# An MLA hybrid block on eight cores: rotary queries turned by VectorE on two places, and evictions placed between the exponentials

### What is the reference?

```python
def hybrid_layer(x, g_in, w_in, conv_w, q_norm_g, w_uq, kv_norm_g, w_ukv, w_out, cos, sin):
    proj = jnp.einsum('bsd,de->bse', rmsnorm(x, g_in), w_in)
    gB, gC, h, z_conv, c_q, c_kv, k_rope, z_attn = jnp.split(proj, PROJ_SPLITS, axis=-1)
    # (A) short gated convolution group
    y_conv = gB * causal_short_conv(gC * h, conv_w) * jax.nn.silu(z_conv)
    # (B) multi-head latent attention: 16 heads, 128 plain + 64 rotary dims
    q = jnp.einsum('bsr,re->bse', rmsnorm(c_q, q_norm_g), w_uq).reshape(b, s, 16, 192)
    q_nope, q_pe = q[..., :128], q[..., 128:]
    kv = jnp.einsum('bsr,re->bse', rmsnorm(c_kv, kv_norm_g), w_ukv).reshape(b, s, 16, 256)
    k_nope, v = kv[..., :128], kv[..., 128:]
    q_pe = apply_rope(q_pe, cos, sin)      # [x1*c - x2*s, x2*c + x1*s]
    k_pe = apply_rope(k_rope[:, :, None, :], cos, sin)
    attn = chunk_causal_attention(concat(q_nope, q_pe), concat(k_nope, k_pe), v)
    y = jnp.concatenate([y_conv, attn * jax.nn.silu(z_attn)], axis=-1)
    return x + jnp.einsum('bse,ed->bsd', y, w_out)     # then a final rmsnorm
# BATCH 2, SEQ 4096, D_MODEL 4096, Q_LORA 1024, KV_LORA 512, key mask by chunks of 64
```

### What does the change do?

On places 0 and 1 (`VROT`) VectorE turns the rotary queries, reading the product from PSUM: one multiplication by the cosines, four of 32 rows by the sines, and one addition. On places 2 and 3 GpSimd still turns them, and ScalarE evicts the product into two buffers in turn. In a step that follows more than two units, ScalarE evicts all but the last two of them between its two exponentials. VectorE does the evictions of a step ahead of the masks, and the gating behind them. Some attention buffers are cut from 512 columns to the widest block of their place; the number of residual buffers stays what it was.

```diff
...
 NT_IN = 88
 WARM = (0, 0, 0, 70)
 EARLY = 2
+VROT = (0, 1)
 NF = 6
 NXB = 3
 NWC = 16
...
         return self.sb(name, zone.take(int(np.prod(shape)) * (2 if dt == BF16 else 4)), shape, dt)
 
     def place_tiles(self):
+        self.VROT = self.place in VROT
         n, n2, eP, eT, nA, nB = self.n, self.n2, self.eP, self.eT, self.nA, self.nB
         sb, zsb, common = self.sb, self.zsb, self.common
         self.at = {}
...
         az = Zone((Z_R + 4 * KB, Z_R + 16 * KB), (0, Z_RB + 4 * n2), *z3_after)
         self.VH = [zsb(az, "VH%d" % i, [eT, 256], BF16) for i in range(2)]
         self.KC = [zsb(az, "KC%d" % i, [2, 512], BF16) for i in range(self.NKC)]
-        self.ACC = zsb(az, "ACC", [2, 512])
-        self.ls = zsb(az, "ls", [2, 512], F32R)
-        self.rl = zsb(az, "rl", [2, 512])
+        self.ACC = zsb(az, "ACC", [2, max(self.blocks)])
+        self.ls = zsb(az, "ls", [2, max(self.blocks)], F32R)
+        self.rl = zsb(az, "rl", [2, max(self.blocks)])
         self.NOC = 2 if self.s0 == 0 else 1
-        self.OC = [zsb(az, "OC%d" % i, [2, 512]) for i in range(self.NOC)]
-        self.raw = zsb(az, "raw", [512])
-        self.qt = zsb(az, "qt", [2, 512])
+        self.OC = [zsb(az, "OC%d" % i, [2, max(self.blocks)]) for i in range(self.NOC)]
+        self.raw = [] if self.VROT else [zsb(az, "raw%d" % i, [max(self.blocks)]) for i in range(2)]
+        self.qt = zsb(az, "qt", [2, max(self.blocks)])
         self.QN = [zsb(az, "QN%d" % i, [2, n], BF16) for i in range(2)]
         self.QR = [zsb(az, "QR%d" % i, [n], BF16) for i in range(2)]
-        self.PT = [zsb(az, "PT%d" % i, [2, 512], BF16) for i in range(4)]
+        self.PT = [zsb(az, "PT%d" % i, [2, max(self.blocks)], BF16) for i in range(4)]
         self.onesr = zsb(az, "onesr", [128], F32R)
         self.WQ = [sb("WQ%d" % i, Z_R + (16 + 8 * i) * KB, [8, 256 - 128 * i], BF16) for i in range(2)]
         self.WKV = [sb("WKV%d" % i, Z_R + (20 - 20 * i) * KB, [4, 512], BF16) for i in range(2)]
...
         self.jk = zsb(yz, "jk", [512], BF16)
         xbz = Zone((self.at["XA0"], self.at["gfin"]), *yz.left())
         self.XR = []
-        while len(self.XR) < (6 if nA == 560 else 8) and max([b - a for a, b in xbz.left()] + [0]) >= 2048:
+        while len(self.XR) < (6 if nA < 640 and self.s0 and self.NG == 3 else 8) and max([b - a for a, b in xbz.left()] + [0]) >= 2048:
             self.XR.append(zsb(xbz, "XR%d" % len(self.XR), [512]))
         self.NXR = len(self.XR)
         assert self.NXR >= 4
...
         self.last_q = [u for u in self.unit_order if u[0] == "r"][-1]
         self.WCE = max(1, int(NS * 0.85) // 64)
 
-    def r_before(self, p, g):
+    def r_nth(self, p, g):
+
+        return [u for u in self.first_units + self.unit_order if u[0] == "r"].index(("r", p, g))
+
+    def r_before(self, p, g, back):
 
         us = [u for u in self.first_units + self.unit_order if u[0] == "r"]
         i = us.index(("r", p, g))
-        return us[i - 1][1:] if i else None
+        return us[i - back][1:] if i >= back else None
 
     def last_of(self, kinds, p):
 
...
         pe.wait_ge(*V.of("ls", p))
         pe_mm(pe, C.psum[:, b_, 0:w], C.onesr[:, :], C.ls[:, u[2], 0:w], True, True).then_inc(*T(u))
         return
-    take(b_, (V if kind == "q" else A, u))
+    if kind == "r" and C.VROT:
+        take(b_, (V, ("turn", p, u[2])))
+    else:
+        take(b_, (V if kind == "q" else A, u))
     if kind in "qr":
         a, b = C.GRP[u[2]]
         i = "qr".index(kind)
...
     take(0, (A, ("exp", x, 0)))
     take(1, (A, ("exp", x, 0)))
     plain(0)
-    pe.wait_ge(*P.of("r", p, g))
+    pe.wait_ge(*(V if C.VROT else P).of("r", p, g))
     rotary(0).then_inc(*T(("qk", x, 0)))
     if len(ti) > 1:
         take(2, (A, ("exp", x, 1)))
...
 
     T, V, A, P = C.T, C.V, C.A, C.P
     kind, p = u[:2]
-    if kind == "q":
+    if kind == "q" or (kind == "r" and C.VROT):
         return
     b_ = C.bank_of[u]
     act.wait_ge(*T.of(*u))
...
             act.e.activation(out=C.rl[:, :, 0:w], in_=C.rl[:, :, 0:w], func=AF.Exp, scale=-1.0).then_inc(*A(("inv", p)))
     elif kind == "r":
         a, b = C.GRP[u[2]]
-        if C.r_before(p, u[2]) is not None:
-            act.wait_ge(*P.of("r", *C.r_before(p, u[2])))
-        act.e.activation(out=C.raw[:, 0:b - a], in_=C.cut(b_, u[2]), func=AF.Copy, scale=1.0).then_inc(*A(u))
+        if C.r_before(p, u[2], 2) is not None:
+            act.wait_ge(*P.of("r", *C.r_before(p, u[2], 2)))
+        act.e.activation(out=C.raw[C.r_nth(p, u[2]) % 2][:, 0:b - a], in_=C.cut(b_, u[2]), func=AF.Copy, scale=1.0).then_inc(*A(u))
     elif kind == "k":
         c = u[2]
         w = min(512 * c + 512, C.eP) - 512 * c
...
         w = C.blocks[g]
         if x >= 2:
             act.wait_ge(*T.of("pv", x - 2))
+        made = C.units_at[x - 1] if x else []
+        soon = max(0, len(made) - 2)
         for i, (j, off, m1) in enumerate(ti):
             act.wait_ge(*T.of("qk", x, i))
             if x >= 2 and i < len(C.step(x - 2)[2]):
                 act.wait_ge(*V.of("sum", x - 2, i))
             act.e.activation(out=C.PT[2 * (x % 2) + i][:, :, off:w], in_=C.psum[:, 2 * i:2 * i + 2, off:w], func=AF.Exp,
                              scale=ATTN_SCALE).then_inc(*A(("exp", x, i)))
-        if x > 0:
-            for u in C.units_at[x - 1]:
-                act_evict(C, act, u)
+            if i == 0:
+                for u in made[:soon]:
+                    act_evict(C, act, u)
+        for u in made[soon:]:
+            act_evict(C, act, u)
         gb = C.gb_of[x] - 1
         if first and gb >= 0:
             w = C.blocks[gb % C.NG]
...
 def dve_evict(C, dve, u):
 
 
-    if u[0] == "s" and u[2]:
-        dve_finish(C, dve, u[1])
+    T, V = C.T, C.V
+    if u[0] == "r" and C.VROT:
+        _, p, g = u
+        a, b = C.GRP[g]
+        w = b - a
+        ps = C.cut(C.bank_of[u], g)
+        dve.wait_ge(*T.of(*u))
+        if C.r_before(p, g, 1) is not None:
+            dve.wait_ge(*V.of("r", *C.r_before(p, g, 1)))
+        dve_tt(dve, C.qt[:, 0, 0:w], ps, C.CSQ[:, 0, a:b], ALU.mult).then_inc(*V())
+        for r in range(0, 128, 32):
+            o = r + 32 if r % 64 == 0 else r - 32
+            dve_tt(dve, C.qt[o:o + 32, 1, 0:w], ps[r:r + 32], C.CSQ[r:r + 32, 1, a:b], ALU.mult).then_inc(*V(("turn", p, g)))
+        dve.wait_ge(*V.of("turn", p, g))
+        if p >= 2:
+            x = C.last_x(p - 2, g)
+            dve.wait_ge(*T.of("qk", x, len(C.step(x)[2]) - 1))
+        dve_tt(dve, C.QR[p % 2][:, a:b], C.qt[:, 0, 0:w], C.qt[:, 1, 0:w], ALU.add).then_inc(*V(u))
     if u[0] != "q":
         return
-    T, V = C.T, C.V
     _, p, g, h = u
     a, b = C.GRP[g]
     dve.wait_ge(*T.of(*u))
...
     for x in range(C.NS):
         if x > 0:
             dve_sums(C, dve, x - 1)
+        made = C.units_at[x - 1] if x else []
+        for u in made:
+            dve_evict(C, dve, u)
         for i, off, m1 in C.masked(x):
             dve.wait_ge(*A.of("exp", x, i))
             dve.e.memset(C.PT[2 * (x % 2) + i][64:128, :, off:m1], 0.0).then_inc(*V(("ms", x, i)))
-        if x > 0:
-            for u in C.units_at[x - 1]:
-                dve_evict(C, dve, u)
+        for u in made:
+            if u[0] == "s" and u[2]:
+                dve_finish(C, dve, u[1])
     dve_sums(C, dve, C.NS - 1)
     for u in C.units_at[C.NS - 1]:
-        dve_evict(C, dve, u)
+        assert u[0] == "s"
+        if u[2]:
+            dve_finish(C, dve, u[1])
     dve_finish(C, dve, C.NGB - 1)
 
 
...
 
 
         kind, p = u[:2]
-        if kind == "r":
+        if kind == "r" and not C.VROT:
             a, b = C.GRP[u[2]]
             w = b - a
+            raw = C.raw[C.r_nth(p, u[2]) % 2]
             pool.wait_ge(*A.of(*u))
-            pool.e.tensor_tensor(out=C.qt[:, 0, 0:w], in0=C.raw[:, 0:w], in1=C.CSQ[:, 0, a:b], op=ALU.mult).then_inc(*C.P())
+            if C.r_before(p, u[2], 1) is not None:
+                pool.wait_ge(*C.P.of("r", *C.r_before(p, u[2], 1)))
+            pool.e.tensor_tensor(out=C.qt[:, 0, 0:w], in0=raw[:, 0:w], in1=C.CSQ[:, 0, a:b], op=ALU.mult).then_inc(*C.P())
             for r in range(0, 128, 32):
                 o = r + 32 if r % 64 == 0 else r - 32
                 pool.wait_ge(*C.P.now())
-                pool.e.tensor_tensor(out=C.qt[o:o + 32, 1, 0:w], in0=C.raw[r:r + 32, 0:w], in1=C.CSQ[r:r + 32, 1, a:b], op=ALU.mult).then_inc(*C.P())
+                pool.e.tensor_tensor(out=C.qt[o:o + 32, 1, 0:w], in0=raw[r:r + 32, 0:w], in1=C.CSQ[r:r + 32, 1, a:b], op=ALU.mult).then_inc(*C.P())
             pool.wait_ge(*C.P.now())
             if p >= 2:
                 x = C.last_x(p - 2, u[2])
...
```

### Where does the old version spend its time?

How to read it: one execution, slowest core, us unless ns; L and a number is a source line. 1 busy time by engine, 2 the same in 40 slices (tenths; PEclk the granted TensorE clock), 3 DMA queues, 4 the chain that set the end, 5 groups by cost and what they waited for, 6 DMA issues and landing times.

```text
span 2534.3 us, 37511 instructions; the slowest of 8 cores (2477.2 to 2534.3 us)
## 1 busy us (share of the span) xinstructions
PE 2430.7 (96%) x14326; PEld 1352.8 (53%) x14326; DVE 1182.2 (47%) x1545; ACT 543.1 (21%) x1053; POOL 238.0 (9%) x257
## 2 busy tenths in 40 slices
PE   6999999999999999999999999987888999999997
PEld 3555555555555555555555555444444566665443
DVE  4646766444544455443336333376666411124224
ACT  5872100000000000001001101455556200001013
POOL 1000000000000000000000000565556000000000
PEclk9999999999999999999999999999999999999999
DMA  8963444444444554440334445499996454448976
GB/s 169 247 155 84 139 137 138 144 148 155 140 146 143 157 157 141 128 116 25 117 117 133 133 115 119 73 131 128 131 134 136 154 154 144 143 144 251 318 247 208
DMA packets 127086, 373.76 MB, mean 147 GB/s; under 512 B 13616, under 2 KB 19376, under 8 KB 126640
## 3 DMA queue, kind: packets, MB, share of 16 engines
q1 hardware_dynamic: 106976, 311.81, 40.3%
q0 software_dynamic: 17616, 55.20, 15.7%
q10 hardware_dynamic: 2304, 4.20, 0.5%
HBM read 401.13 MB, written 58.79 MB: 181 GB/s over the span
## 4 chain that ended last, share of the span: by engine, by line
PE 88%; DMA 5%; DVE 2%; issue 2%; ACT 2%; POOL 1%; SPq 0%; ACTq 0%; POOLq 0%; DVEq 0%
PE ps L633 87%; DMA WQ_a<-w_uq_t 3%; PE ps L820 1%; POOL qt_a L1798 1%; DVE HB_a L1268 0%; DMA XG<-x_own 0%; ACT HB_a L1249 0%; DMA stg_a<-w_in_t 0%; ACT rl_a L1166 0%; DMA ust<-w_in_t 0%; DMA YB_a<-ysp 0%; SPq L1988 0%; ACTq L1251 0%; POOLq L2050 0%; POOL qt_a L1794 0%
## 5 line engine op out<-in xcount | busy, mean ns | idle before, releaser
L633 PE MATMUL ps<-XG,ws_a 128*128 128x360 bf16 (+2 forms) x7296 | 1272.7, 337 | 1.0 <-DVE ws_a L1268 1.0
L633 PEld LDWEIGHTS ps<-XG,ws_a 128*128 128x128 bf16 x7296 | 713.8, 98 | 554.8 <-issue 1.6
L1268 DVE TENSOR_TENSOR ws_a<-stg_a,g_in 128x1024 bf16<-128x1024 f32 x304 | 358.3, 1220 | 169.3 <-DMA stg_a<-w_in_t 169.3
L633 PE MATMUL ps<-XG,uw_a 128*128 128x360 bf16 (+1 forms) x1152 | 206.4, 342 | 24.9 <-DMA XG<-x_own 20.0
L633 PEld LDWEIGHTS ps<-XG,uw_a 128*128 128x128 bf16 x1152 | 113.3, 99 | 117.5 <-issue 33.1
L633 PE MATMUL ps<-YA_a,WO_a 128*128 128x360 bf16 x1024 | 159.4, 316 | 0.0
L633 PE MATMUL ps<-G_a,WO_a 128*128 128x360 bf16 x1024 | 158.8, 316 | 0.0
L633 PE MATMUL ps<-CQG_a,WQ_a 128*128 128x360 bf16 (+1 forms) x576 | 117.5, 360 | 31.1 <-DMA WQ_a<-w_uq_t 25.1
L1268 DVE TENSOR_TENSOR ACC_a<-ACC_a,PT_a 128x1024 f32<-128x1024 f32 (+7 forms) x128 | 133.5, 1043 | 22.9 <-ACT PT_a L1204 14.7
L1204 ACT ACTIVATE PT_a<-ps 128x1024 bf16<-128x1024 f32 (+7 forms) x152 | 106.6, 747 | 123.8 <-PE ps L820 63.4
L633 PEld LDWEIGHTS ps<-G_a,WO_a 128*128 128x128 bf16 x1024 | 100.2, 98 | 56.0
(11 more groups left out here) (152 smaller groups left out, 1799.6 us busy)
## 6 DMA issues: line engine op xcount, KB each, us to landing
stg_a<-w_in_t SPq DMA_DIRECT2D x304, 512.0 KB, 5.5
WO_a<-wbf SPq DMA_DIRECT2D x128, 512.0 KB, 4.3
wbf<-w_out_t POOLq DMA_DIRECT2D x64, 512.0 KB, 19.2
XA_a<-x_own SPq DMA_DIRECT2D x32, 360.0 KB, 4.2
outA<-HA_a SPq DMA_DIRECT2D x32, 360.0 KB, 13.4
ust<-w_in_t SPq DMA_DIRECT2D x21, 512.0 KB, 9.9
XG<-x_own POOLq DMA_DIRECT2D x15, 616.0 KB, 12.3
wst_a<-w_ckv SPq DMA_DIRECT2D x16, 576.0 KB, 5.4
```

Of the source, the lines that this page charges most:

```text
L633: return pe.e.matmul(o, l, r, start=start, stop=stop, skip_group_check=True)
L1268: return dve.e.tensor_tensor(out=o, in0=a, in1=b, op=op)
```

### How fast was the old version?

| | |
|---|---|
| time, median of 3 runs | 2536.89 us (2536.74 to 2583.93) |
| profiled execution: its own time, and the span of its slowest core | 2535.88 us, 2534.3 us |
| place 0: cores 0 and 4 | 2534.3 and 2534.3 us, clock 0.989 and 0.988 |
| place 1: cores 1 and 5 | 2516.1 and 2523.1 us, clock 0.997 and 0.996 |
| place 2: cores 2 and 6 | 2488.7 and 2483.8 us, clock 0.994 and 0.996 |
| place 3: cores 3 and 7 | 2493.1 and 2477.2 us, clock 0.993 and 0.997 |
| busy on core 0 | PE 96%, DVE 47%, ACT 21%, POOL 9% |
| chain that ended last, core 0 | PE 88%, DMA 5%, DVE 2%, issue 2%, ACT 2%, POOL 1% |

### Did it help?

About level: a run takes 0.38% more time than it did.

The changed kernel takes 2547.7 us (median, 2543.76 to 2872.65 over 7 runs) against 2536.89 us for the kernel before in the same comparison: a ratio of 1.0038, with a 95% interval of 1.0028 to 1.0049. The profiled execution took 2547.01 us, with a span of 2545.4 us.

The account below looks back on a forecast made before the run. Core 0 was held by TensorE waits with DMA 97% busy, the second place by VectorE. Core 0 falls about 20 us to 2512; core 5 (2523.1 us), unchanged to 8 us slower, ends last: likeliest 2524 us, range 2503 to 2550.

Parts of the forecast that it names:

- GpSimd's turn delayed the weight loads: Core 0 attention: query-weight loads issued some 4 us earlier, five times, returning at most 20 of 25.1 us of TensorE waits.
- evicting between the exponentials returns some of the wait behind the logarithm: Core 0 attention: TensorE's 23.8 us wait behind ScalarE's logarithm of the sums may shrink by 5 to 10 us.
- core 0 gains 20 us and ends near 2512 us: Place 0: fewer TensorE waits and some clock regained take core 0 from 2534.3 to about 2512 us.
- place 1 is unchanged to 8 us slower, with VectorE near 290 of 300 us: Second place: VectorE rises from 247 towards 290 of 300 us; TensorE, busy 283, has little to win.
- The sum: Second place, VectorE: 247 busy of 300 us plus about 43 us of turns reaches 290, less an unsized regain.
- GpSimd's silence: Second place: VectorE regains some time once GpSimd stops turning; no size given.
- The counter-case: Second place: VectorE becomes the limit, turns delay sums and exponentials 4 us per block, core 5 near 2590 us; over 2% slower: 0.04.

### Why was the prediction wrong: the turn was priced as work, and it cost as a wait?

**The main cause.** The turn of the rotary queries by VectorE makes the kernel slower (2547.7 us, before 2536.9), by two mechanisms. On place 0 it holds a PSUM bank through five operations, 2.7 to 3.4 us, where ScalarE's copy had freed it after one of 0.47 us, and TensorE waits for that bank: 34.9 us between 1600 and 1950 us. With ScalarE's copy put back and VectorE turning the copy, place 0 took 2505.3 us on one chip and 2517.2 us on another, where the kernel before took 2527.7 and 2533.2 us on the same two chips and the changed kernel, in a third comparison, 2540.1 us. The copy, in the kernel before (core 0, 1580 to 2000 us):

```profile
...
L1174 ACT ACTIVATE raw_a<-ps 128x360 f32<-128x360 f32 x16 | 7.5, 471 | 17.4 <-PE ps L633 17.3
...
```

On place 1 it stands as a block of 2.7 to 4.2 us in VectorE's order, ahead of the masks and running sums that TensorE and ScalarE need. With VectorE turning ScalarE's copy in one block that place took 2545.3 us, and with the same six operations spread over three steps 2517.4 us (on the other chip, where place 1 of the kernel before takes 2 us more); with the turn given back to GpSimd and all else of the change kept, it took 2506.4 us instead of the 2542.7 us of the changed kernel. With the turn moved to VectorE and neither new order, the kernel took 1.0059 times the time of before.

**Right in direction: GpSimd's turn delayed the weight loads.** The forecast was that the loads would be issued earlier and return up to 20 of 25.1 us. TensorE's waits for weights on core 0 went to nothing, and with the turn back on GpSimd they were 35.9 us. The load of 512 KB then landed in 7.1 us instead of 15.0:

```profile
...
WQ_a<-w_uq_t POOLq DMA_DIRECT2D x8, 512.0 KB, 15.0
...
```

```profile
...
WQ_a<-w_uq_t POOLq DMA_DIRECT2D x8, 512.0 KB, 7.1
...
```

(DMA issues of core 0, 1550 to 1950 us: count, KB each, median us to landing; before, then after.) Not all of this is GpSimd's doing. With VectorE turning from the SBUF copy, GpSimd was just as free, and the same program on place 0 waited 3.3 us for weights in one kernel, where the load landed in 9.3 us, and 16.4 us in another, where it landed in 13.6 us. In the changed kernel TensorE, held up behind the turn, also came for its weights later, which may be part of why no wait is left; no run separates it.

**Right: evicting between the exponentials returns some of the wait behind the logarithm.** Forecast 5 to 10 us of 23.8; the wait fell by 9.7 us. ScalarE's order does it: between 1640 and 1940 us the wait was 12.7 us in the changed kernel, 12.1 us with VectorE's old order put back, and 27.7 us with ScalarE's old order put back as well.

**Wrong: core 0 gains 20 us and ends near 2512 us.** This is the step that failed on place 0, which came to 2540.1 us. The prediction took the turn there as six operations that an engine with room (204 busy of 300 us) could absorb, and never asked when the PSUM bank under it comes free. Only two banks serve these projections in turn, so a bank held 2 to 3 us longer is a wait of TensorE two units later. A gain of the forecast size was there all the same: freed of that wait, the place ran 22 us below the kernel before on one chip and 16 us below it on another.

**Wrong: place 1 is unchanged to 8 us slower, with VectorE near 290 of 300 us.** The two steps that failed here are that VectorE would fill up, and that this filling would be the cost. Place 1 lost about 20 us, and VectorE was not fuller: busy 239 of 300 us, where it had been 247 before the change. Over the whole span of core 1 the turns took 75.8 us (on core 0 83.7 us, the 84 us of the forecast), and VectorE's busy time rose by only 9.6 us, from 1351.9 to 1361.5. The sum added 43 us of turns in the 300 us (they took 38) and gave no number for GpSimd's silence, which was worth the other 66 us over the span: with the turn back on GpSimd and all else of the change kept, VectorE was busy 1354.1 us without a single turn, so its other work took 68 us longer than in the changed kernel. The groups of core 1, 1500 to 2050 us, before and then after (count, busy us, mean ns):

```profile
...
L1268 DVE TENSOR_TENSOR ACC_b<-ACC_b,PT_b 128x1024 f32<-128x1024 f32 x112 | 151.9, 1356 | 8.9 <-ACT PT_b L1204 0.5
L1268 DVE TENSOR_TENSOR ACC_b<-ACC_b,PT_b 128x560 f32<-128x560 f32 x157 | 128.8, 820 | 17.5 <-ACT PT_b L1204 3.7 <-ACT VH_b L1186 0.5 <-ACT KC_b L1181 0.5
...
L1594 DVE CAST ACC_b<-PT_b 128x560 f32<-128x560 bf16 x15 | 12.9, 862 | 2.3 <-ACT PT_b L1204 0.9
...
```

```profile
...
L1281 DVE TENSOR_TENSOR ACC_b<-ACC_b,PT_b 128x1024 f32<-128x1024 f32 x109 | 133.4, 1223 | 8.9 <-DVE ACC_b L1281 0.5
...
L1281 DVE TENSOR_TENSOR ACC_b<-ACC_b,PT_b 128x560 f32<-128x560 f32 x157 | 116.3, 741 | 26.2 <-ACT PT_b L1215 13.6 <-ACT VH_b L1195 0.5 <-ACT rl_b L1175 0.2
...
L1622 DVE CAST ACC_b<-PT_b 128x560 f32<-128x560 bf16 x15 | 6.8, 452 | 1.9 <-ACT PT_b L1215 0.5
...
```

The same sum of 1024 columns takes 1223 ns instead of 1356, that of 560 columns 741 instead of 820, and the cast of 560 columns 452 instead of 862; with the turn back on GpSimd and all else of the change kept they were 1356, 897 and 863 ns. Not every form differs: the cast of 1024 columns from `PT` took 686 and 684 ns. The Trainium skill (SBUF — State Buffer, Who interferes with whom) states that a VectorE instruction with two SBUF inputs contends with a GpSimd instruction that reads SBUF, and that casts can take the shared port pair as well. The rows above agree: additions and a cast are longer in the kernels in which GpSimd multiplies from SBUF. The runs show that the time comes and goes with GpSimd's turn; which port makes it, they do not separate.

**The counter-case had the mechanism and not the size.** It said that turns would delay sums and exponentials by 4 us in each block, and named VectorE's saturation as the reason and 2590 us as the price. The delay came without saturation: in the trace of core 1 of the changed kernel a mask of 0.3 us waited behind a turn until 1707.34 us and TensorE stood idle for 2.43 us. The counter-case priced it at 67 us. It cost some 20 us against the kernel before and 36 us against the same kernel with the turn on GpSimd, which is 1.5 us for each of the 24 turns of place 1 and not 4; single waits reached 2.4 us (TensorE behind a mask) and 4.1 us (ScalarE behind a sum).

**What the new orders did.** With GpSimd turning they made place 1 faster by 15 us (2521.4 to 2506.4 us), while the two buffers alone made no difference there (2523.4 to 2523.1 us); place 0 came to 2534.6 us with them, 7 us slower than the kernel before on the same chip, with 35.9 us of waits for weights. With VectorE turning they brought nothing on place 1: 2538.9 us without them, 2542.7 us with them. Putting the masks ahead of the evictions again gave 9 us on place 0, of which up to 6 us can be the chip, and 6 us on place 1, where TensorE's waits for masks fell from 17.0 to 11.1 us, ScalarE's 17.4 us of waits for masks went, and its waits for sums rose from 36.8 to 49.6 us: the order mostly moved the delay and did not remove it.

### What carries over to other kernels?

Moving work to an engine with idle time has three prices: its busy time, how long it holds what it reads (here one of two PSUM banks), and how long everything behind it in that engine's order stands still; only the first can be read from a busy share. Copy out of a scarce buffer first and do the long work from the copy, and cut a burst into pieces where short operations behind it release other engines. When cores share the maximum, look at each place by itself: a gain of some 30 us on one place did not move the kernel's time while the other was last.

### What did the runs show of the hardware?

The end of GpSimd's multiplications was worth more than expected: VectorE took over 75.8 us of turns on core 1 and 83.7 us on core 0, and its busy time over the span rose by 9.6 and 39.4 us. With the same orders of evictions and the turn on GpSimd, VectorE was busy 1354.1 us on core 1 and 1205.7 us on core 0, so its work other than turns was 68 us longer on each of the two cores beside GpSimd's turns. The granted clock went with TensorE's gaps in these two traces: between 1600 and 2000 us of core 0 it was 0.94 in the changed kernel, with 39.3 us of waits behind the turn, and 0.99 once the copy had removed them, so part of what the copy gained on place 0 is time in which the array ran at 2.4 GHz and not at 1.2 GHz.
